# Fetching the next block's tokens a block early, and storing the output in half-row pieces

## The chip, the cores and the metric

The kernel runs on the eight cores of one Trainium2 chip, each core with its own share of the batch. The time is device microseconds (us) of the slowest core. Differences of over 2% count as faster or slower.

## What is computed

One layer of a hybrid decoder, on 2048 new prompt tokens and 128 sampled tokens for each core. Cut to what matters here:

```python
h = x + 0.5 * _swiglu(_rmsnorm(x, norm_ffn1), w_ffn1_gu, w_ffn1_down)
u = _rmsnorm(h, norm_mix)
proj = u @ w_in
...   # convolution, SSD (chunks of 128, state carried along), pooling branch
h = h + (g[:, :, 0] * a_branch + g[:, :, 1] * b_branch) @ w_o
h = h + 0.5 * _swiglu(_rmsnorm(h, norm_ffn2), w_ffn2_gu, w_ffn2_down)
pg = jax.nn.sigmoid((_rmsnorm(h, norm_ple) @ w_ple_gate).astype(jnp.float32)).astype(x.dtype)
h = h + pg * (p @ w_ple)
...
y_prompt = _rmsnorm(hp, norm_final)
y_sample = _rmsnorm(hs, norm_final)
```

x is (8, 2048, 1024) for the prompt and (128, 8, 1024) for the samples, in float32; a core has one prompt sequence (`xp`, 2048 rows of 1024) and 128 sample rows (`xs`).

## The kernel before

A core works in blocks: four prompt blocks of T = 512 tokens (blocks 0 to 3), then one sample block of 128 tokens (block 4). `block` does them one after the other: `load_tokens`, the first `ffn`, the `mixer`, the second `ffn`, `ple`, a last `rmsnorm` into `yfin`, `store_tokens`. Blocks 0 to 3 hand on the SSM state `S`, the convolution tail and the pooling tail; nothing else of a block is used by the next.

Activations lie feature-major in `h` (128 features on the partitions, eight chunks, tokens along the row). The rows in memory are token-major, so both ends of a block transpose on TensorE (PE). `load_tokens` takes 128 rows (a tile, 512 KB) at a time with one DMA from the SP queue into one of two staging buffers `xst`, transposes it in eight 128x128 pieces into two PSUM banks (`tr`, recorded at L246) and has ScalarE (ACT) copy one bank and VectorE (DVE) the other into `h`. `store_tokens` does the reverse for a tile of 128 tokens: four transposes into a bank and an ACT copy, four more and a DVE copy, both into one `xst` buffer of 128x1024, and one DMA of 512 KB to `yp`. Loads and stores take the same two buffers in turn (`xst_rr`); so do the sample block's pooling loads. `load_tokens` serves the small per-layer input too, with the buffers `pst`.

`tmp()` hands out one of three 128x512 float32 buffers `tmpA` in turn; the SwiGLU halves, the gates and `ple` use them for the result of an ACT function (L259) that DVE multiplies with a PSUM bank.

Weights (bf16) go through four slots `wsl` of 1 MB. In block 0 the Pool queue loads them from the float32 inputs, cast on the way, and the SP queue writes each slot to a scratch tensor `wscr`; in later blocks the Pool queue loads them from `wscr`. A load waits until PE has finished with what the slot held, and in block 0 until its scratch write has left it.

Each engine runs its instructions in program order. `Prog.add` gives an instruction semaphore waits for the writer of what it reads and for the readers of what it overwrites. A DMA takes one of 12 semaphores of its queue in turn and waits for the DMA that had it last (12 issues earlier). All DMA issues stand at L289, all matmuls at L243, transposes at L246, ACT functions at L259, copies at L280 (ACT) and L282 (DVE).

Of the kernel before, what the change touches and what calls it, by code (L numbers as in the profile page):

```python
# [11 lines left out]
T = 512  # L12
NCH = T // 128
NBLK = 2048 // T
# [6 lines left out]
DO_SAMPLE = True  # L21
# [180 lines left out]
def build(debug=False):  # L202
# [4 lines left out]
    def din(name, shape):  # L207
        return nc.dram_tensor(name, list(shape), F32, kind="ExternalInput").ap()

    def dout(name, shape):  # L210
        return nc.dram_tensor(name, list(shape), F32, kind="ExternalOutput").ap()

    xp = din("xp", [2048, 1024]); xs = din("xs", [128, 1024])
    ssm0 = din("ssm0", [16, 32, 64, 128]); conv0 = din("conv0", [48, 4096]); pool0 = din("pool0", [16, 15, 1024])
    pp = din("pp", [2048, 256]); psm = din("psm", [128, 256])
# [8 lines left out]
    yp = dout("yp", [2048, 1024]); ys = dout("ys", [128, 1024])  # L224
# [3 lines left out]
    def sb(name, shape, dt=F32, n=1):  # L228
        t = es.enter_context(nc.sbuf_tensor("sb_" + name, list(shape), dt))
        return Buf(t, n)  # L230
# [6 lines left out]
    def psum():  # L237
        b = banks[bank_rr[0] % 8]
        bank_rr[0] += 1
        return b  # L240
# [4 lines left out]
    def tr(out, in_, ident):  # L245
        P.add('pe', lambda e: e.transpose(out.ap, in_.ap, ident.ap), [in_, ident], [out])  # L246
# [31 lines left out]
    def cp(eng, out, in_):  # L278
        if eng == 'act':
            P.add('act', lambda e: e.copy(out.ap, in_.ap), [in_], [out])  # L280
        else:
            P.add(eng, lambda e: e.tensor_copy(out.ap, in_.ap), [in_], [out])  # L282
# [4 lines left out]
    def dma(q, out, in_, is_out=False, slow=False):  # L287
        kw = {'allow_slow_non_contiguous': True} if slow else {}
        P.add(q, lambda e: e.dma_start(out=out.ap, in_=in_.ap, **kw), [in_], [out], dma=True, is_out=is_out)  # L289
# [12 lines left out]
    def Vb(b, ap=None, i=0):  # L302
        return V(b.t[:] if ap is None else ap, b.r[i])
# [78 lines left out]
    h = sb("h", [128, 8, T], F32, 8)  # L382
# [8 lines left out]
    xst = [sb("xst%d" % i, [128, 1024]) for i in range(2)]  # L391
    xst_rr = [0]
# [30 lines left out]
    def tmp():  # L423
        b = tmpA[tmp_rr[0] % 3]
        tmp_rr[0] += 1
        return b
# [33 lines left out]
    def ffn(w_gu, w_d, gname, n):  # L460
        rmsnorm(h, 8, 1024, gname, 0, xn, n)
        for jt in range(0, NF, 4):
            nf = min(4, NF - jt)
            wg = load_w([(w_gu[:, jt * 128:(jt + nf) * 128], 8, 0)])
            wu = load_w([(w_gu[:, DFF + jt * 128:DFF + (jt + nf) * 128], 8, 0)])
            for f in range(nf):
                pg = psum(); pu = psum()
                for k in range(8):
                    mm(V(pg.t[:, 0:n], pg.r[0]), V(wg.t[:, k, f * 128:(f + 1) * 128], wg.r[0]), V(xn.t[:, k, 0:n], xn.r[k]),
                       start=(k == 0), stop=(k == 7))  # L470
                for k in range(8):
                    mm(V(pu.t[:, 0:n], pu.r[0]), V(wu.t[:, k, f * 128:(f + 1) * 128], wu.r[0]), V(xn.t[:, k, 0:n], xn.r[k]),
                       start=(k == 0), stop=(k == 7))
                sg = tmp()
                act(V(sg.t[:, 0:n], sg.r[0]), V(pg.t[:, 0:n], pg.r[0]), AF.Silu)
                tt('dve', V(hid.t[:, jt + f, 0:n], hid.r[jt + f]), V(pu.t[:, 0:n], pu.r[0]), V(sg.t[:, 0:n], sg.r[0]), ALU.mult)

        def ev(m, psv):
            stt(V(h.t[:, m, 0:n], h.r[m]), psv, 0.5, V(h.t[:, m, 0:n], h.r[m]), ALU.mult, ALU.add)
        linear(w_d, NF, 0, 1024, hid, n, ev)  # L480

    def load_tokens(dram_rows, dst, ncols_tok, nchunk_feat, stage_bufs, to_bf16):
        ntok = dram_rows.shape[0]
        for i in range(ntok // 128):
            st = stage_bufs[xst_rr[0] % 2]
            xst_rr[0] += 1
            F = nchunk_feat * 128
            dma('sp', V(st.t[:, 0:F], st.r[0]), V(dram_rows[i * 128:(i + 1) * 128, :]))
            for k0 in range(0, nchunk_feat, 4):
                nk = min(4, nchunk_feat - k0)  # L490
                ps = psum()
                for k in range(nk):
                    tr(V(ps.t[:, k * 128:(k + 1) * 128], ps.r[0]), V(st.t[:, (k0 + k) * 128:(k0 + k + 1) * 128], st.r[0]), Vb(ident_f))
                eng = 'act' if (k0 // 4) % 2 == 0 else 'dve'
                cp(eng, V(dst.t[:, k0:k0 + nk, i * 128:(i + 1) * 128], *dst.r[k0:k0 + nk]),
                   V(ps.t[:, 0:nk * 128].rearrange("p (k t) -> p k t", k=nk), ps.r[0]))

    def store_tokens(src, dram_rows, n):
        for i in range(n // 128):
            st = xst[xst_rr[0] % 2]  # L500
            xst_rr[0] += 1
            for k0 in range(0, 8, 4):
                ps = psum()
                for k in range(4):
                    tr(V(ps.t[:, k * 128:(k + 1) * 128], ps.r[0]), V(src.t[:, k0 + k, i * 128:(i + 1) * 128], src.r[k0 + k]), Vb(ident_f))
                cp('act' if k0 == 0 else 'dve', V(st.t[:, k0 * 128:(k0 + 4) * 128], st.r[0]), V(ps.t[:, :], ps.r[0]))
            dma('sp', V(dram_rows[i * 128:(i + 1) * 128, :]), V(st.t[:, :], st.r[0]), is_out=True)

    PV = max(15 + T, 16 * 23)
    assert PV == 527  # L510
# [464 lines left out]

    blk_ctr = [0]

    def block(x_rows, p_rows, y_rows, n, sample, first, last):
        cur_blk[0] = blk_ctr[0]
        blk_ctr[0] += 1  # L980
        w_idx[0] = 0
        load_tokens(x_rows, h, n, 8, xst, False)
        ffn(w_gu1, w_d1, "g_ffn1", n)
        mixer(n, sample, first, last)
        ffn(w_gu2, w_d2, "g_ffn2", n)
        ple(p_rows, n)
        rmsnorm(h, 8, 1024, "g_final", 0, yfin, n)
        store_tokens(yfin, y_rows, n)

    nblk = NBLK if PROMPT_BLOCKS is None else PROMPT_BLOCKS  # L990
    for blk in range(nblk):
        rows = slice(blk * T, (blk + 1) * T)
        block(xp[rows, :], pp[rows, :], yp[rows, :], T, False, blk == 0, blk == NBLK - 1)
    if DO_SAMPLE:
        block(xs, psm, ys, 128, True, False, False)

# [62 lines left out]
```

How the kernel before makes its waits and increments, by code:

```python
        def run(e, eng):  # L133
            for i in self.ins[e]:
                for key, d in i.waits.items():
                    sem = sems[key[1]] if key[0] == 'c' else dsems[key[1]][key[2]]
                    eng.wait_ge(sem, d.val)
                bi = i.fn(eng)
                if i.dma:
                    bi.then_inc(dsems[e][i.slot], 16)
                elif i.signal:
                    bi.then_inc(sems[e], 1)
            if e == 'sp':
                done = {}
                for d in outs:
                    k = (d.eng, d.slot)
                    done[k] = max(done.get(k, 0), d.val)
                for (q, j), v in done.items():
                    eng.wait_ge(dsems[q][j], v)
```

## Time and profile before

| what | value |
|---|---|
| time, three runs | 4588.41 us median (4455.04, 4588.41, 4688.57) |
| the profiled execution | 4455.82 us, span of its slowest core (core 6) 4454.2 us |
| spans of the eight cores in it | 4408.4 to 4454.2 us |
| mean granted TensorE clock of a core | 0.753 to 0.765 |
| PE, DVE, ACT, POOL busy | 70%, 29%, 26%, 13% of the span |
| share of 16 DMA engines: software (Pool) queue, hardware (SP) queue | 31.8%, 12.8% |

The clock is the share of 2.4 GHz that TensorE was granted; 0.50 is 1.2 GHz. The span is that from the first to the last instruction of the core; 1.6 us of the execution's time lie outside it.

### The profile page before, as it was taken

What the parts mean: (1) busy time and instruction counts of PE and PEld (TensorE: products, weight loads), DVE (VectorE), ACT (ScalarE), POOL (GpSimd) and SP (SyncE); (2) the same over time, 40 slices, a digit from 0 to 9 for tenths busy, and PEclk for the clock granted to TensorE, in tenths of its full rate; (3) what the DMA queues carried; (4) which work ended last, traced back from release to release, by engine and by line L of the source; (5) the groups of instructions that cost most, each with busy time, mean ns of one, the idle gap of its engine ahead of it and who ended that gap; (6) DMA issues with size and microseconds to landing.
All of it is one profiled execution on the core that took longest, in us unless ns stands there. A gap on an engine that the chain in (4) does not pass through costs nothing.

```text
span 4454.2 us, 47566 instructions; the slowest of 8 cores (4408.4 to 4454.2 us)
## 1 busy us (share of the span) xinstructions
PE 3138.7 (70%) x14461; PEld 1542.2 (35%) x14461; DVE 1311.6 (29%) x2507; ACT 1164.4 (26%) x2274; POOL 572.7 (13%) x1258
## 2 busy tenths in 40 slices
PE   6857877778687789786877988537775985323436
PEld 2323333333333334343333443213332444323335
DVE  2133332122333322323333232213330232434342
ACT  1124431122144411313443122114430221111212
POOL 1022210000121100002220000011200001100001
PEclk8777768878777699897767998757667986656567
DMA  9944359983111133331101333791029544233246
GB/s 187 185 70 85 62 100 179 194 191 118 68 44 42 53 111 131 113 118 48 43 29 68 141 135 124 42 37 39 29 59 65 134 144 157 88 94 88 88 140 219
DMA packets 237012, 452.26 MB, mean 102 GB/s; under 512 B 56222, under 2 KB 180542, under 8 KB 203470
## 3 DMA queue, kind: packets, MB, share of 16 engines
q0 software_dynamic: 130016, 325.44, 31.8%
q1 hardware_dynamic: 106750, 123.78, 12.8%
q8 instruction: 125, 2.05, 0.2%
q14 instruction: 121, 0.99, 0.1%
HBM read 421.38 MB, written 93.63 MB: 116 GB/s over the span
## 4 chain that ended last, share of the span: by engine, by line
PE 58%; DMA 18%; DVE 10%; issue 6%; ACT 4%; another core or an unknown queue 2%; SPq 1%; DVEq 0%; ACTq 0%; POOL 0%; POOLq 0%
PE bank L243 48%; DMA sb_wsl<-wscr 5%; PE bank L814 5%; PE bank L246 5%; DMA sb_wsl<-w_gu 3%; DMA sb_arena<-ssm 2%; DMA sb_arena<-conv 2%; DMA sb_wsl<-w_d 2%; DVE sb_arena L276 2%; DMA sb_wsl<-w_in 1%; DVE sb_ck_yo L837 1%; DVE sb_arena L262 1%; ACT sb_arena L259 1%; DVE sb_arena L858 1%
## 5 line engine op out<-in xcount | busy, mean ns | idle before, releaser
L243 PE MATMUL bank<-sb_xn,sb_wsl 128*128 128x512 bf16 (+1 forms) x6720 | 1461.5, 381 | 215.3 <-DMA sb_wsl<-wscr 96.4
L243 PEld LDWEIGHTS bank<-sb_xn,sb_wsl 128*128 128x128 bf16 x6720 | 664.6, 108 | 1012.3 <-issue 496.7
L243 PE MATMUL bank<-sb_arena,sb_wsl 128*128 128x512 bf16 (+1 forms) x2880 | 602.9, 371 | 237.2 <-DMA sb_wsl<-wscr 172.7
L243 PEld LDWEIGHTS bank<-sb_arena,sb_wsl 128*128 128x128 bf16 x2880 | 275.9, 104 | 549.0 <-issue 332.3
L259 ACT ACTIVATE sb_tmpA<-bank 128x512 f32<-128x512 f32 (+1 forms) x340 | 181.1, 533 | 997.1 <-PE bank L243 980.2
L262 DVE TENSOR_TENSOR sb_arena<-bank,sb_tmpA 128x512 bf16<-128x512 f32 (+3 forms) x260 | 159.1, 612 | 827.8 <-PE bank L243 617.2
L289 POOL DMA_DIRECT2D sb_wsl<-wscr x296 | 179.9, 608 | 1696.2 <-PE bank L243 1654.7
L270 POOL TENSOR_SCALAR sb_arena<-sb_ident_b,sb_vec 128x128 bf16<-128x128 bf16 x512 | 228.2, 446 | 189.0 <-ACT sb_ck_B_tm L280 104.8
L814 PE MATMUL bank<-sb_dt_acs,sb_ident_f 32*128 32x512 f32 (+1 forms) x320 | 250.9, 877 | 0.0
L246 PE MATMUL bank<-sb_ident_f,sb_arena 128*128 128x128 f32 (+1 forms) x432 | 89.5, 377 | 228.5 <-DMA sb_arena<-ssm 102.7
L280 ACT CAST sb_arena<-bank 128x512 bf16<-128x512 f32 (+1 forms) x209 | 105.2, 503 | 497.4 <-PE bank L243 381.4
L243 PE MATMUL bank<-sb_arena,sb_ones_b 128*128 128x512 bf16 (+1 forms) x280 | 99.5, 424 | 180.6 <-ACT sb_arena L259 175.9
L259 ACT ACTIVATE sb_ck_W<-bank,sb_tm 128x128 bf16<-128x128 f32 x544 | 193.9, 367 | 84.2 <-PE bank L814 48.0
L259 ACT ACTIVATE sb_arena<-sb_h 128x512 bf16<-128x512 f32 (+1 forms) x200 | 102.2, 558 | 416.7 <-PE bank L243 270.4
L259 ACT ACT_TABLE_LOAD x121 | 155.2, 1283 | 181.6 <-PE bank L243 169.4
L246 PE MATMUL bank<-sb_ident_f,sb_S 128*128 128x128 f32 x240 | 79.3, 399 | 156.2 <-DVE sb_S L276 156.2
L837 DVE TENSOR_TENSOR sb_ck_yo<-bank,sb_tm 128x256 f32<-128x256 f32 x136 | 57.8, 425 | 362.8 <-PE bank L243 362.8
L243 PE MATMUL bank<-sb_arena 128*128 128x512 bf16 (+2 forms) x776 | 163.9, 367 | 0.9 <-DVE sb_arena L282 0.8
L246 PEld LDWEIGHTS bank<-sb_ident_f,sb_arena 128*128 128x128 f32 (+1 forms) x432 | 76.7, 203 | 242.2 <-issue 241.8
L276 DVE SCALAR_TENSOR_TENSOR sb_h<-bank,sb_h 128x512 f32<-128x512 f32 (+1 forms) x80 | 49.0, 612 | 340.2 <-PE bank L243 339.7
L262 DVE TENSOR_TENSOR sb_ck_W<-sb_ck_W,sb_ck_CBm 128x512 bf16<-128x512 bf16 (+1 forms) x160 | 98.8, 625 | 159.8 <-ACT sb_ck_W L259 153.2
L259 ACT ACTIVATE sb_arena<-sb_arena 128x512 bf16<-128x512 f32 (+1 forms) x112 | 49.9, 485 | 335.0 <-DVE sb_arena L262 302.9
(122 smaller groups left out, 2642.7 us busy)
## 6 DMA issues: line engine op xcount, KB each, us to landing
sb_wsl<-wscr POOLq DMA_DIRECT2D x208, 1024.0 KB, 6.5
wscr<-sb_wsl SPq DMA_DIRECT2D x52, 1024.0 KB
sb_wsl<-wscr POOLq DMA_DIRECT2D x48, 512.0 KB, 6.3
sb_wsl<-w_gu POOLq DMA_DIRECT2D x20, 1024.0 KB, 25.3
o_ssm_s<-sb_arena SPq DMA_DIRECT2D x16, 1024.0 KB
sb_wsl<-wscr POOLq DMA_DIRECT2D x16, 768.0 KB, 5.8
sb_xst<-xp SPq DMA_DIRECT2D x16, 512.0 KB
sb_wsl<-w_d POOLq DMA_DIRECT2D x8, 1024.0 KB, 29.4
```

The source lines that it names most:

```text
L243: P.add('pe', lambda e: e.matmul(out.ap, lhsT.ap, rhs.ap, start=start, stop=stop), [lhsT, rhs], [out])
L246: P.add('pe', lambda e: e.transpose(out.ap, in_.ap, ident.ap), [in_, ident], [out])
L259: P.add('act', lambda e: e.activation(out.ap, in_.ap, func, **kw), rd, [out])
L262: P.add(eng, lambda e: e.tensor_tensor(out.ap, in0.ap, in1.ap, op), [in0, in1], [out])
L270: P.add(eng, lambda e: e.tensor_scalar(out.ap, in0.ap, a1, a2, op0, op1), rd, [out])
L276: P.add('dve', lambda e: e.scalar_tensor_tensor(out.ap, in0.ap, a, in1.ap, op0, op1), rd, [out])
L280: P.add('act', lambda e: e.copy(out.ap, in_.ap), [in_], [out])
L289: P.add(q, lambda e: e.dma_start(out=out.ap, in_=in_.ap, **kw), [in_], [out], dma=True, is_out=is_out)
L814: P.add('pe', (lambda ps, lhs: lambda e: e.matmul(ps.t[:, 0:n], lhs, dtb["acs"].t[:, 0:n], start=False, stop=True))(ps, lhs), [ident_f.r[0 ...
L837: P.add('dve', (lambda yo_, pso, c, hs: lambda e: e.tensor_tensor(yo_.t[:, :].rearrange("p (h d) -> p h d", h=4), pso.t[:, 0:256].rearrang ...
L858: P.add('dve', (lambda s0, ps, b0_: lambda e: e.tensor_tensor(s0.t[:, b0_:b0_ + 2, :, :], s0.t[:, b0_:b0_ + 2, :, :], ps.t[:, 0:512].rearr ...
```

## The change

While a block works, the first two tiles of the next block's tokens (one, for the sample block) are already fetched into `xst`: `block` calls `prefetch_x` right behind its own `load_tokens`, and the next `load_tokens` skips as many loads (`npre`). `load_tokens` chooses its buffer by the tile's number instead of the shared counter. `store_tokens` no longer uses `xst`: each bank of 128x512 goes into a `tmpA` buffer and is stored with a DMA of its own (256 KB, half of each of 128 rows), so a prompt block has eight stores instead of four.

```diff
-    def load_tokens(dram_rows, dst, ncols_tok, nchunk_feat, stage_bufs, to_bf16):
+    def load_tokens(dram_rows, dst, ncols_tok, nchunk_feat, stage_bufs, to_bf16, npre=0):
         ntok = dram_rows.shape[0]
         for i in range(ntok // 128):
-            st = stage_bufs[xst_rr[0] % 2]
-            xst_rr[0] += 1
+            st = stage_bufs[i % 2]
             F = nchunk_feat * 128
-            dma('sp', V(st.t[:, 0:F], st.r[0]), V(dram_rows[i * 128:(i + 1) * 128, :]))
+            if i >= npre:
+                dma('sp', V(st.t[:, 0:F], st.r[0]), V(dram_rows[i * 128:(i + 1) * 128, :]))
...
+    def prefetch_x(dram_rows):
+        ntile = min(2, dram_rows.shape[0] // 128)
+        for i in range(ntile):
+            dma('sp', V(xst[i].t[:, 0:1024], xst[i].r[0]), V(dram_rows[i * 128:(i + 1) * 128, :]))
+        return ntile
+
     def store_tokens(src, dram_rows, n):
         for i in range(n // 128):
-            st = xst[xst_rr[0] % 2]
-            xst_rr[0] += 1
             for k0 in range(0, 8, 4):
                 ps = psum()
                 for k in range(4):
                     tr(...)
-                cp('act' if k0 == 0 else 'dve', V(st.t[:, k0 * 128:(k0 + 4) * 128], st.r[0]), V(ps.t[:, :], ps.r[0]))
-            dma('sp', V(dram_rows[i * 128:(i + 1) * 128, :]), V(st.t[:, :], st.r[0]), is_out=True)
+                st = tmp()
+                cp('act' if k0 == 0 else 'dve', V(st.t[:, 0:512], st.r[0]), V(ps.t[:, :], ps.r[0]))
+                dma('sp', V(dram_rows[i * 128:(i + 1) * 128, k0 * 128:(k0 + 4) * 128]), V(st.t[:, 0:512], st.r[0]), is_out=True)
...
-        load_tokens(x_rows, h, n, 8, xst, False)
+        load_tokens(x_rows, h, n, 8, xst, False, npre=npre_x[0])
+        npre_x[0] = prefetch_x(next_x) if next_x is not None else 0
```

The SP queue between block 0 and block 1, before (`d_sp9` and the like are the semaphores of DMAs of this queue, `s_pe`, `s_act`, `s_dve` those of the engines):

```order
L289 DMA yp<-sb_xst0 128x1024 [waits s_dve,d_sp7]
L289 DMA yp<-sb_xst1 128x1024 [waits s_dve,d_sp8]
L289 DMA yp<-sb_xst0 128x1024 [waits s_dve,d_sp9]
L289 DMA yp<-sb_xst1 128x1024 [waits s_dve,d_sp10]
L289 DMA sb_xst0<-xp 128x1024 [waits d_sp9]
L289 DMA sb_xst1<-xp 128x1024 [waits d_sp10]
L289 DMA sb_xst0<-xp 128x1024 [waits d_sp11,s_pe,d_sp1]
L289 DMA sb_xst1<-xp 128x1024 [waits d_sp0,s_pe,d_sp2]
```

The same place of the SP queue in the changed kernel:

```order
L289 DMA yp<-sb_tmpA2 128x512 [waits s_act,d_sp9]
L289 DMA yp<-sb_tmpA0 128x512 [waits s_dve,d_sp10]
L289 DMA yp<-sb_tmpA1 128x512 [waits s_act,d_sp11]
L289 DMA yp<-sb_tmpA2 128x512 [waits s_dve,d_sp0]
L289 DMA yp<-sb_tmpA0 128x512 [waits s_act]
L289 DMA yp<-sb_tmpA1 128x512 [waits s_dve]
L289 DMA yp<-sb_tmpA2 128x512 [waits s_act,d_sp3]
L289 DMA yp<-sb_tmpA0 128x512 [waits s_dve,d_sp4]
L289 DMA sb_xst0<-xp 128x1024 [waits s_pe,d_sp5]
L289 DMA sb_xst1<-xp 128x1024 [waits s_pe,d_sp6]
L289 DMA sb_xst0<-xp 128x1024 [waits d_sp5,s_pe,d_sp7]
L289 DMA sb_xst1<-xp 128x1024 [waits d_sp6,s_pe,d_sp8]
```

Before, all four loads of block 1 stand behind the stores and the first two wait for stores to leave the buffers. Now the first two loads in this place are tiles 2 and 3 of block 1, which wait for PE alone (its transposes of tiles 0 and 1), and the last two are tiles 0 and 1 of block 2.

ACT at the same place, before, from the copies of `yfin` to those into `h`:

```order
L280 COPY sb_xst0<-bank4 128x512 [waits s_pe,d_sp11]
L280 COPY sb_xst1<-bank6 128x512 [waits s_pe,d_sp0]
L280 COPY sb_xst0<-bank0 128x512 [waits s_pe,s_dve,d_sp7]
L280 COPY sb_xst1<-bank2 128x512 [waits s_pe,s_dve,d_sp8]
L280 COPY sb_h<-bank4 128x4x128 [waits s_pe]
```

And in the changed kernel:

```order
L280 COPY sb_tmpA2<-bank4 128x512 [waits s_pe]
L280 COPY sb_tmpA1<-bank6 128x512 [waits s_pe]
L280 COPY sb_tmpA0<-bank0 128x512 [waits s_pe,s_dve,d_sp10]
L280 COPY sb_tmpA2<-bank2 128x512 [waits s_pe,s_dve,d_sp0]
L280 COPY sb_h<-bank4 128x4x128 [waits s_pe]
```

The four copies of ACT stand where they stood; two of them wait for a store as before, now for one of half the size that went out three stores earlier.

The SP queue at the start of block 0 in the changed kernel:

```order
L289 DMA sb_xst0<-xp 128x1024
L289 DMA sb_xst1<-xp 128x1024
L289 DMA sb_xst0<-xp 128x1024 [waits d_sp9,s_pe]
L289 DMA sb_xst1<-xp 128x1024 [waits d_sp10,s_pe,d_sp0]
L289 DMA sb_xst0<-xp 128x1024 [waits d_sp11,s_pe,d_sp1]
L289 DMA sb_xst1<-xp 128x1024 [waits d_sp0,s_pe,d_sp2]
L289 DMA wscr<-sb_wsl0 128x4096 [waits d_pool4,d_sp3]
```

The fifth and sixth loads are new here: they wait for PE's transposes of tiles 2 and 3, and the scratch writes of the weights, 70 in the first ffn and what follows, stand behind them.

## Rows read from the trace of the kernel before

**Rows 1.** The profile's page: the span, the engines' busy time, and its chain that ended last.

```profile
span 4454.2 us, 47566 instructions; the slowest of 8 cores (4408.4 to 4454.2 us)
PE 3138.7 (70%) x14461; PEld 1542.2 (35%) x14461; DVE 1311.6 (29%) x2507; ACT 1164.4 (26%) x2274; POOL 572.7 (13%) x1258
PE 58%; DMA 18%; DVE 10%; issue 6%; ACT 4%; another core or an unknown queue 2%; SPq 1%; DVEq 0%; ACTq 0%; POOL 0%; POOLq 0%
```

**Rows 2.** The view of the waits: all of the span, then from 10 to 30 us.

```profile
PE bank L246 <- DMA sb_xst<-xp: 54.6, 14, 12.3
...
PE bank L246 <- DMA sb_xst<-xp: 20.2, 3, 12.3
```

**Rows 3.** The chain from block 0 to block 1: start us, us, what.

```profile
997.95 2.73 DMA yp<-sb_xst
...
1002.26 2.99 DMA yp<-sb_xst
...
1005.32 5.04 DMA sb_xst<-xp
...
1012.66 3.63 DMA sb_xst<-xp
```

**Rows 4.** Timeline there: start us, us, engine, instruction [idle before, and its releaser].

```profile
996.24 0.34 SPq L289 DMA_DIRECT2D yp<-sb_xst  x1
1003.81 0.34 SPq L289 DMA_DIRECT2D sb_xst<-xp  x1
1008.06 1.94 PE L246 MATMUL bank<-sb_ident_f,sb_xst 128*128 128x128 f32 x8 [7.91 <-DMA sb_xst<-xp]
1016.63 1.94 PE L246 MATMUL bank<-sb_ident_f,sb_xst 128*128 128x128 f32 x8 [0.89 <-DMA sb_xst<-xp]
```

**Rows 5.** Timeline there: the copies of a bank for the first, second and last half.

```profile
992.74 0.58 ACT L280 COPY sb_xst<-bank 128x512 f32<-128x512 f32 x1 [3.65 <-PE bank L246]
995.42 0.69 DVE L282 COPY sb_xst<-bank 128x512 f32<-128x512 f32 x1 [0.77 <-PE bank L246]
1001.44 0.69 DVE L282 COPY sb_xst<-bank 128x512 f32<-128x512 f32 x1 [0.52 <-ACT sb_xst L280]
1032.64 0.60 ACT L259 ACTIVATE sb_tmpA<-bank 128x512 f32<-128x512 f32 x1
```

**Rows 6.** Timeline at the third and the last boundary.

```profile
2667.22 6.24 SPq L289 DMA_DIRECT2D yp<-sb_xst  x4
2687.81 1.77 PE L246 MATMUL bank<-sb_ident_f,sb_xst 128*128 128x128 f32 x8 [0.49 <-DMA sb_xst<-xp]
3657.95 1.94 PE L246 MATMUL bank<-sb_ident_f,sb_xst 128*128 128x128 f32 x8 [8.23 <-DMA sb_xst<-xs]
3660.07 0.69 DVE L282 COPY sb_h<-bank 128x512 f32<-128x512 f32 x1 [6.96 <-PE bank L246]
```

**Rows 7.** The Pool queue's weight loads around the first boundary (timeline).

```profile
981.38 1.14 POOL L289 DMA_DIRECT2D sb_wsl<-wscr  x2 [9.29 <-PE bank L243]
1045.43 0.53 POOL L289 DMA_DIRECT2D sb_wsl<-wscr  x1 [62.92 <-PE bank L243]
```

**Rows 8.** Windows in block 0: PE, PEld, DVE, ACT, POOL busy (count), PEclk, DMA share, GB/s.

```profile
20.00:30.00 10.00, 4.67 (x19) 3.27 (x20) 3.90 (x11) 3.49 (x7) 0.00 (x0) 0.66 1.08 268
30.00:40.00 10.00, 6.73 (x13) 1.35 (x14) 5.39 (x8) 3.26 (x6) 0.00 (x0) 0.51 1.08 168
50.00:60.00 10.00, 10.00 (x48) 4.51 (x46) 2.08 (x3) 1.47 (x3) 1.75 (x2) 1.00 0.65 170
70.00:80.00 10.00, 0.73 (x3) 0.28 (x3) 0.00 (x0) 0.60 (x1) 0.00 (x0) 0.73 1.08 205
```

**Rows 9.** Timeline of block 0's start: first scratch write, last tile, first refill of a slot.

```profile
22.54 0.33 SPq L289 DMA_DIRECT2D wscr<-sb_wsl  x1
25.77 1.60 PE L246 MATMUL bank<-sb_ident_f,sb_xst 128*128 128x128 f32 x8 [0.47 <-DMA sb_xst<-xp]
53.15 0.88 POOL L289 DMA_DIRECT2D sb_wsl<-w_gu  x1 [41.08 <-PE bank L243]
```

**Rows 10.** Windows of the ffn's matmuls (PE busy, count, PEclk, DMA), then of all engines.

```profile
1036.00:1060.00 24.00, 24.00 (x93) 0.82 0.23 88
1871.00:1895.00 24.00, 24.00 (x113) 1.00 0.24 89
...
1750.00:1780.00 30.00, 30.00 (x140) 13.62 (x139) 3.46 (x5) 2.78 (x5) 3.18 (x6) 1.00 0.54 174
```

More of the change, by code:

```diff
@@ L976, in build, with block @@
     blk_ctr = [0]
-    def block(x_rows, p_rows, y_rows, n, sample, first, last):
+    npre_x = [0]
+    def block(x_rows, p_rows, y_rows, n, sample, first, last, next_x=None):
         cur_blk[0] = blk_ctr[0]
@@ L992, in build @@
         rows = slice(blk * T, (blk + 1) * T)
-        block(xp[rows, :], pp[rows, :], yp[rows, :], T, False, blk == 0, blk == NBLK - 1)
+        if blk + 1 < nblk:
+            nxt = xp[(blk + 1) * T:(blk + 2) * T, :]
+        else:
+            nxt = xs if DO_SAMPLE else None
+        block(xp[rows, :], pp[rows, :], yp[rows, :], T, False, blk == 0, blk == NBLK - 1, next_x=nxt)
     if DO_SAMPLE:
```

## The prediction

> **What bounds the kernel now.** I began with the page. PE is busy for 70% of the span, the chain that ended last runs over PE for 58% of it and over DMAs for 18% [rows 1]. So a change pays only where PE stands still, and what this one touches is the seam between two blocks, of which there are four. The view of the waits says how much lies there: PE waits 54.6 us for `xp` tiles, 20.2 us of them in the first 30 us of the program, where nothing can be fetched earlier. The other three seams thus hold 34.4 us [rows 2]. The last one, where the sample tokens come in, has a wait of 8.2 us of its own [rows 6]. No more than 42.6 us, 1% of the span, is there for this change to take directly, and that settles most of the question before any detail.
>
> The chain at the first seam shows why they are there: store of tile 1 (2.73 us to landing), two copies, store of tile 3 (2.99 us), load of tile 1 (5.04 us), its transposes, load of tile 3 (3.63 us) [rows 3]. Two buffers are shared between stores and loads, and each link waits for the last. From the issue of the first store at 996.24 to the end of the last transposes at 1016.63 + 1.94 = 1018.57 the seam takes 22.3 us [rows 4]. At the third seam it is 2689.58 - 2667.22 = 22.4 us [rows 6]. I take the second to be like them.
>
> Does anything else bound the seam? The weights do not: the Pool queue put the last two of the four slots' loads out at 981.38, and the next one waits for PE until 1045.43, well into the next ffn [rows 7]. So what the seam loses, the whole block behind it gets.
>
> **A prompt seam after the change.** I name the halves of the four output tiles h0 to h7; ACT copies the even ones and DVE the odd ones. The ring is `tmpA`, three buffers, so h3 waits for the store of h0, h4 for that of h1, and so on. The trace has no store of 256 KB. The stores of 512 KB in the chain take 2.73 and 2.99 us; a half-size one can take no longer, so 3.0 is one end. The other end is half of the 2.73, some 1.4 us, if all of it went by bytes; since the loads of 512 KB also need 3.6 to 5.0 us and never look like pure bytes, I take 2.6, nearer to the measured stores.
>
> With 2.6 and the copies' 0.58 and 0.69 us [rows 5]: h0 is copied at 993.3 and its store is out by 993.5; h1 is copied at 996.1 and out at 996.2, landed at 998.8; h2 follows at 996.9; h3 (buffer of h0) goes out at 997.9 and lands at 1000.5; h4 is copied once h1 has landed, out at 999.7, landed at 1002.3; h7, in h4's buffer, is copied by 1003.1 and out at 1003.2. Before, the last copy ended at 1001.44 + 0.69 = 1002.1. So the ring of three makes the last store some 1 us later. PE does not wait for that: it has the fetched tiles 0 and 1 and begins on them at about 1000.2, behind the last transpose of `yfin`, and is done at 1003.8. Tiles 2 and 3 stand behind h7's store on the SP queue, so they go out at 1003.3 and 1003.7. Loads issued near each other took 1008.06 - 1003.81 = 4.25 us and 5.04 us [rows 3, 4]. That makes tile 2 ready at 1007.6, tile 3 at about 1009.0, and the last transposes end at 1011.0 (1.94 us a tile). The seam is then 14.8 us instead of 22.3: a gain of 7.5 us. At the slow end (3.0 us for a store, and 6 us for tile 3, as it shares the DMA engines with tile 2 and h7) the end is 1012.6, a gain of 6.0. At the fast end (1.4 us, 3.63 us for a load) it is about 1009, a gain of 9.5. **Three seams: 22 us, between 18 and 28.**
>
> The Trainium skill speaks against splitting a store ("DMA: Bandwidth & Descriptors", in the section on the anatomy of one DMA): a transfer has a constant part of about 2 us, and only the rest goes by bytes; its table of rules says to merge many small transfers. An estimate from that page is that a half store is 0.6 us shorter than a whole one, so about 2.2 us here. With that the gain of a seam would be about 7.8 us in place of 7.5. Those stores go by another queue than the page's fit, and no row here shows one of 256 KB.
>
> **The sample seam.** PE can begin on `xs` right behind the last transposes of `yfin`, about 8 us before 3657.95. But `h` is complete only when DVE has copied its half, and DVE stands on h7 until about 3653.9 (as above, 7.1 us behind the first store at 3646.73), so that copy ends near 3654.6 where it now ends at 3660.07 + 0.69 = 3660.76 [rows 6]. Gain 6.2 us, between 5.5 and 8.2 (the whole wait). The pooling load that is now queued behind `xs` must still wait for its transposes, but PE needs it only in the mixer, 80 us on.
>
> **Block 0.** Here the change adds work to a stage that is short of DMA: the two tiles for block 1, 1.05 MB, go out as soon as tiles 2 and 3 are transposed, by 27.4 us, when the DMA engines are fully busy [rows 8, 9]. At the 168 to 268 GB/s of these rows they take 3.9 to 6.2 us of them. The engines fall to a share of 0.65 in the window from 50 us, as PE frees a slot only at 53.15 us; that gap, some 3.5 us, swallows part of the delay. PE stands still for the weights from 70 to 80 us, so what is left reaches it. I take a loss of 3 us, between 6 and a gain of 1 (a later scratch write leaves the engines to the weight loads that PE waits for). The first scratch write is queued behind the new loads and moves from 22.5 to about 27.5 us; the slot that it frees is wanted only at 53.15 us, so this costs nothing.
>
> **The rest.** Eight issues instead of four for each block on the SP queue cost 0.34 us each, beside PE's work, and are in the sum above. The first three SwiGLU results need the buffers of h5 to h7, at 1032.64 us before and about 1025 now, and those stores have landed at about 1006: nothing, and a store would have to take 20 us to change that. At the very end the last tile goes out in halves: 0 to 1 us gained, 0.5 taken.
>
> **The sum.** 22 + 6.2 - 3 + 0.5 = 26 us, between 18 + 5.5 - 6 = 18 and 28 + 8.2 + 1 + 1 = 38. Against the profiled execution that is 4455.8 - 26 = 4430 us. The median of the three runs is 133 us above that execution and the three are 234 us apart, nine times the effect; I make the forecast against the median, 4588.4 - 26 = 4562 us, 0.6%. About 2%, 92 us, is what a measurement of this kernel can tell from no change.
>
> **The rivals.**
> (A) The cover is less than I think: the three-buffer ring paces the seam. For it: three buffers for eight halves, and each turn costs a store's landing. Against: two buffers for four whole tiles paced it before. If a half store under the traffic of eight cores took 4.5 us, h7 would go out at about 1007 and the seam gain would fall to 3 or 4 us; total 10 us, 4578 us.
> (B) It does what it says, and the weight stage gives it all back: block 0 loses its 6 us, and each block starts sooner but meets a weight load that isn't there, so that PE waits in the ffn instead of at the seam. Against: the slots are full at the seam [rows 7]. Only the sample block, where PE waits for weights soon after, could do this. Total 5 us or less, 4584 us.
> (C) It ends slower. The place is the dense ffn stage behind a seam, the mechanism the granted clock. At 0.82 PE does 93 of its matmuls in 24 us, at 1.00 it does 113 [rows 10], so a stretch that falls from the one to the other takes 22% longer. There are eight windows of 30 us at full clock in block 1, of which one is shown [rows 10], 240 us, and such stages in three blocks. The gain of 26 us is gone when 120 us of these 720 change level, and 2% slower needs 540 us. For it: the first stage behind the first seam does stand at 0.82, and the cores differ by 45.8 us in span with the same work [rows 1]. Against: the change removes 7 us of idle in 800, the dense stages stay as they are. If a third of the stages changed level, 240 x 0.22 = 53 us would be lost, net 27 us slower, 4615 us. On this the Trainium skill says ("TensorE: Matmul & The Clock Gate", the part on the clock gate) that a current limiter takes a die to 13/16 of the clock while three of its cores run dense matmuls. By that rule, cores that reach the ffn together would lose more; the row at 0.82 agrees with the level.
> (D) More than forecast: the full 42.6 us, because tiles 2 and 3 come in time too. It would need their loads ahead of the stores; they are behind them. 4546 us.
>
> **How the numbers follow.** The forecast (18 to 38 us gained) has 0.70, (A) 0.08, (B) 0.07, (C) 0.10 in all of which 0.03 is over 2%, (D) 0.02; another 0.03 for effects I have no mechanism for. Faster by over 2% would need twice what the seams hold, or a shift of the clock the good way: 0.04. Slower by over 2%: 0.04. Within 2%: 0.92. The range has to hold the time of a new median, whose level may be that of the lowest or of the highest of the three runs: from 4455 - 38 = 4417 to 4688.6 - 10 = 4679 us.
>
> **What would show it.** In the changed kernel the wait of PE for `xp` tiles should fall from 54.6 to about 32 us, with one of 3 to 4 us at each seam, for tile 2; the seam should take some 17.5 us from h0's store at 993.5 to the last transposes (14.8 from the point used above). ACT and DVE should wait for `yp` stores of about 2.6 us. `xs` should cost PE no wait. In block 0 the ffn should end up to 6 us later. I would be wrong in the mechanism if PE stood as long at the seams, and in the sign if the mean clock fell by 0.01 or more: of a clock of 0.76 that is 1.3%, some 41 of PE's 3138.7 busy us [rows 1], more than the whole gain.

## The result, and the profile after

| | before | after |
|---|---|---|
| median of 39 runs each | 4485.45 us | 4449.98 us |
| lowest run | 4432.34 us | 4407.65 us |
| ratio after to before | | 0.9952, 95% interval 0.9932 to 0.9972 |
| spans of the profiled execution, mean of 8 cores | 4439.6 us | 4409.5 us |
| slowest core in it | 4454.2 us | 4427.0 us |
| mean clock of a core | 0.753 to 0.765 | 0.757 to 0.764 |

The change makes the kernel faster by 0.48%, between 0.28 and 0.68%: some 21 us, 13 to 30. That is far under 2%, and with so many runs it is clear of zero all the same. Medians include executions in which a die runs at a lower clock; the ratio compares those that were not disturbed, and so do the comparisons below.

The page of the kernel after. Its lines answer to [rows 1]: PE's busy time is the same to 2 us (core 6 there, core 3 here), so most of the time came out of PE's idle time.

```profile
span 4427.0 us, 47622 instructions; the slowest of 8 cores (4387.2 to 4427.0 us)
PE 3137.1 (71%) x14461; PEld 1535.5 (35%) x14461; DVE 1310.5 (30%) x2507; ACT 1165.4 (26%) x2274; POOL 571.8 (13%) x1258
PE 57%; DMA 20%; DVE 11%; issue 6%; ACT 5%; another core or an unknown queue 0%; SPq 0%; DVEq 0%; POOL 0%; ACTq 0%; POOLq 0%
```

The view of the waits, for all of the span and, in the last line, from 10 to 30 us (the first two lines answer to [rows 2]). PE's wait for `xp` tiles went from 54.6 to 37.0 us, from 14 waits to 6, and the wait for `xs` is no longer in the list. 19.8 us of the 37.0 are those of the program's start, so 17.2 us are left at three seams, 5.7 us each.

```profile
PE bank L246 <- DMA sb_xst<-xp: 37.0, 6, 12.2
ACT sb_tmpA L280 <- DMA yp<-sb_tmpA: 13.5, 7, 3.5
DVE sb_tmpA L282 <- DMA yp<-sb_tmpA: 6.5, 5, 1.5
...
PE bank L246 <- DMA sb_xst<-xp: 19.8, 3, 12.2
```

The first seam in the timeline (start us, us, engine, instruction, idle before and its releaser); it answers to [rows 4, 5].

```profile
992.40 0.59 ACT L280 COPY sb_tmpA<-bank 128x512 f32<-128x512 f32 x1 [3.60 <-PE bank L246]
993.11 10.76 SPq L289 DMA_DIRECT2D yp<-sb_tmpA  x8
999.87 2.04 PE L246 MATMUL bank<-sb_ident_f,sb_xst 128*128 128x128 f32 x16
1002.08 0.59 ACT L280 COPY sb_tmpA<-bank 128x512 f32<-128x512 f32 x1 [3.48 <-DMA yp<-sb_tmpA]
1002.72 0.69 DVE L282 COPY sb_tmpA<-bank 128x512 f32<-128x512 f32 x1 [3.27 <-ACT sb_tmpA L280]
1004.02 8.47 SPq L289 DMA_DIRECT2D sb_xst<-xp  x4
1008.39 3.65 PE L246 MATMUL bank<-sb_ident_f,sb_xst 128*128 128x128 f32 x16 [6.48 <-DMA sb_xst<-xp]
```

PE goes from the last transposes of `yfin` straight into those of the two fetched tiles at 999.87. It is through with them in 2.0 us, then stands still for 6.48 us: the loads of tiles 2 and 3 go out at 1004.02, behind the eighth store, and both are there when PE goes on. Before, a single tile took it 1.94 us [rows 4]. The granted clock tells why (windows: PE, PEld, DVE, ACT and POOL busy, clock, DMA share, GB/s; the first tile of before, then the two fetched and the two late tiles of after):

```profile
1008.00:1010.00 2.00, 1.94 (x8) 1.57 (x8) 0.00 (x0) 0.58 (x1) 0.00 (x0) 0.50 0.64 225
```

```profile
999.87:1001.91 2.04, 2.04 (x17) 1.80 (x16) 0.00 (x0) 0.00 (x0) 0.00 (x0) 0.94 0.45 169
1008.39:1012.04 3.65, 3.65 (x16) 3.24 (x16) 0.69 (x1) 1.21 (x3) 0.00 (x0) 0.50 0.20 55
```

In before PE had waited 7.91 us when its first tile came, and worked on it at 0.50, the 1.2 GHz level. In after it came straight from the transposes of `yfin` and did the fetched tiles at 0.94, nearly all at the 2.4 GHz level; behind the wait of 6.48 us it was at 0.50 again. So the change takes two things from a seam. As means of the eight cores and the three prompt seams, PE's waits for `xp` fell from 11.7 to 6.3 us, and its busy time with the 32 transposes of `xp` tiles from 7.4 to 5.5 us, at a mean clock of 0.76 in place of 0.54.

From ACT's first copy to the end of the transposes the seam takes 1012.04 - 992.40 = 19.6 us, and took 1018.57 - 992.74 = 25.8 us.

To compare kernels over all cores I measure a seam from ACT's first copy of `yfin` to DVE's first product into `xn`, and a block between two seams. Means of the eight cores of the profiled executions, in us:

| | start to seam 1 | seams 1, 2, 3 | blocks 1, 2, 3 | sample seam | last block |
|---|---|---|---|---|---|
| before | 982.3 | 32.7, 32.9, 32.4 | 804.0, 800.3, 943.3 | 20.1 | 791.8 |
| after | 984.4 | 25.8, 25.6, 24.6 | 803.9, 801.5, 941.9 | 13.1 | 788.9 |

The seams shrink by 6.9, 7.3, 7.7 and 7.0 us, 28.9 in all; block 0 grows by 2.1 us; blocks 1 to 3 differ by 0.3 us in sum; the last block is 2.9 us shorter. That is the 30 us between the mean spans. A prompt seam's 7.3 us are the 5.4 us of waiting and the 1.9 us of faster transposes. The seams come out alike in the other kernels below; the rest of this sum does not. Between kernels that do the same work there, or nearly so, the start of seam 1 lies anywhere from 976 to 990 us, block 3 (with the tail stores of before) takes 941 to 978 us, and the last block 789 to 794 us. So neither the 2.1 us of block 0 nor the 2.9 us of the last block is shown to come from the change, and it is partly luck that the mean spans differ by no more than the seams. The ratio of all runs says 21 us, with 30 at the edge of its interval.

### The profile page after: what moved, and what is told of

It reads as the page before. It is cut to its first block, busy times and chain, and to the rows that moved or that the text cites. A ratio compares the mean times of both kernels' runs of the same rounds, so it can differ in the third digit from the quotient of the medians.

```text
span 4427.0 us, 47622 instructions; the slowest of 8 cores (4387.2 to 4427.0 us)
## 1 busy us (share of the span) xinstructions
PE 3137.1 (71%) x14461; PEld 1535.5 (35%) x14461; DVE 1310.5 (30%) x2507; ACT 1165.4 (26%) x2274; POOL 571.8 (13%) x1258
## 3 DMA queue, kind: packets, MB, share of 16 engines
q0 software_dynamic: 130016, 325.44, 31.3%
q1 hardware_dynamic: 109198, 123.78, 13.2%
## 4 chain that ended last, share of the span: by engine, by line
PE 57%; DMA 20%; DVE 11%; issue 6%; ACT 5%; another core or an unknown queue 0%; SPq 0%; DVEq 0%; POOL 0%; ACTq 0%; POOLq 0%
PE bank L243 47%; DMA sb_wsl<-wscr 6%; PE bank L819 5%; PE bank L246 4%; DMA sb_wsl<-w_gu 4%; DMA sb_arena<-ssm 2%; DMA sb_wsl<-w_d 2%; DMA sb_arena<-conv 2%; DMA sb_wsl<-w_in 2%; DVE sb_arena L276 2%; DVE sb_ck_yo L842 1%; DVE sb_arena L625 1%; ACT sb_arena L259 1%; DVE sb_arena L262 1%; DVE sb_arena L863 1%
```

## The experiments

Ten kernels beside before and after, one of them profiled under two labels. Each ratio is to runs of before on the same chip; the first four, the next four and the last two kernels ran on three different chips.

| kernel | seams 1, 2, 3 | sample seam | block 3 | end of block 0's first ffn | ratio, 95% interval |
|---|---|---|---|---|---|
| before | 32.7, 32.9, 32.4 | 20.1 | 943.3 | 201.2 | 1 |
| after | 25.8, 25.6, 24.6 | 13.1 | 941.9 | 205.9 | 0.9952 (0.9932 to 0.9972) |
| split only | 32.1, 32.3, 31.3 | 19.9 | 963.2 | 199.6 | 1.0026 (0.9999 to 1.0053) |
| whole-row stores | 26.2, 25.2, 24.9 | 13.1 | 957.2 | 203.1 | 0.9963 (0.9930 to 0.9997) |
| fetch behind the ffn | 26.2, 25.9, 25.2 | 13.5 | 964.3 | 198.5 | 0.9955 (0.9924 to 0.9985) |
| four tiles | 18.2, 17.7, 17.5 | 13.0 | 974.9 | 203.7 | 0.9907 (0.9867 to 0.9946) |
| ring of seven | 24.0, 25.0, 23.3 | 11.6 | 950.9 | 202.9 | 0.9946 (0.9914 to 0.9977) |
| more traffic in block 0 | 25.7, 26.2, 24.7 | 12.7 | 942.8 | 204.3 | not timed |
| four tiles, ring of seven | 17.8, 17.6, 17.3 | 11.5 | 940.9 | 197.2 | 0.9890 (0.9852 to 0.9928) |
| tails in rows | 26.0, 25.4, 25.0 | 12.6 | 796.8 | 205.1 | 0.9596 (0.9562 to 0.9631) |
| place without bytes, twice | 26.1, 25.6, 25.1; 26.1, 25.6, 24.6 | 13.2; 13.0 | not read; 977.6 | 200.5; 200.8 | not timed |
| all together | 17.9, 17.0, 17.7 | 11.5 | 799.9 | 200.0 | 0.9554 (0.9505 to 0.9603) |

"End of block 0's first ffn" is the start of DVE's last product into `h` there, mean of eight cores.

**Split only.** `block` fetches nothing ahead.

```diff
-        npre_x[0] = prefetch_x(next_x) if next_x is not None else 0
+        npre_x[0] = 0
```

> The half-row stores through tmpA stay, nothing is fetched ahead: all four token loads go out behind the last store and no longer wait for a store to land. Measured from ACT's first copy of yfin to DVE's first product into xn, a seam took 32.7 us before and 25.3 us with the whole change (means of the eight cores, three prompt seams); the sample seam 20.1 and 13.1. If the fetching brings the gain (my theory), the prompt seams come to 29 to 32 us and the sample seam to 18 to 20 us, and the kernel gains 2 to 10 us on before (ratio 0.998 to 1.000). If decoupling loads from stores brings it (the rival), the seams come to 26 to 27 us and the ratio to 0.995 to 0.996.

The prompt seams lose 0.6 to 1.1 us, the sample seam 0.2 us. Two waits of this kernel:

```profile
PE bank L246 <- DMA sb_xst<-xp: 53.4, 12, 12.1
...
PE bank L246 <- DMA sb_xst<-xs: 8.4, 1, 8.4
```

PE waits as long as before for `xp` and `xs` [rows 2, 6], and the 32 transposes of a seam take it 7.3 us at a clock of 0.53, nearly as before (means). So the fetching earns the gain, and the decoupling of loads from stores by itself does not. I had expected a ratio of up to 1.000; at 1.0026, with 1.000 just inside its interval, no gain is shown, and block 3 is 20 us longer than in the profile of before. That is a difference in a block that the change leaves alone; the run on the tails below says where it can come from.

**Whole-row stores.** Fetching as in the change, but a tile is stored with one DMA from one of two buffers (memory of `y1` and `BmA`).

```diff
+            st = outb[out_rr[0] % 2]
+            out_rr[0] += 1
...
-                st = tmp()
-                cp('act' if k0 == 0 else 'dve', V(st.t[:, 0:512], st.r[0]), V(ps.t[:, :], ps.r[0]))
-                dma('sp', V(dram_rows[i * 128:(i + 1) * 128, k0 * 128:(k0 + 4) * 128]), V(st.t[:, 0:512], st.r[0]), is_out=True)
+                cp('act' if k0 == 0 else 'dve', V(st.t[:, k0 * 128:(k0 + 4) * 128], st.r[0]), V(ps.t[:, :], ps.r[0]))
+            dma('sp', V(dram_rows[i * 128:(i + 1) * 128, :]), V(st.t[:, :], st.r[0]), is_out=True)
```

> Two tiles are fetched ahead as in the change, but the output is stored in whole rows of 512 KB from two buffers of its own (memory that the mixer uses). If the size of the stores is of no account (my theory), the seams are within 1 us of the change's (25.3 us prompt, 13.1 us sample) and the ratio to before is that of the change, 0.993 to 0.997. If the half-row pieces earn part of the gain, the seams are 2 us or more longer; if they cost something (a rule against splitting), they are 1 us or more shorter.

All four seams are within 0.4 us of the change's, and so are the parts: 6.5 us of waiting and 5.5 us of transposes at a clock of 0.76. The half-row pieces neither earn nor cost time; what they do is let the stores use `tmpA`, so that `xst` is free for the fetch.

**Fetch behind the ffn.** `prefetch_x` moves behind the first `ffn`.

```diff
-        npre_x[0] = prefetch_x(next_x) if next_x is not None else 0
         ffn(w_gu1, w_d1, "g_ffn1", n)
+        npre_x[0] = prefetch_x(next_x) if next_x is not None else 0
```

> The two tiles are fetched behind the first ffn of a block instead of ahead of it, so that in block 0 they do not share the DMA engines with the weights. The seams stay at 25.3 and 13.1 us in either theory. If the fetch costs block 0 its 3 us (my term of the sum), the end of block 0's first ffn comes 2 to 6 us sooner than with the change and the ratio to before is some 0.0007 lower than the change's. If that traffic was hidden, block 0 is within 1 us of the change's.

The first ffn ends 7.4 us sooner than with the change, 2.7 us sooner than before. Before fetches nothing either, so this time scatters by some 2 us or more from kernel to kernel, and one pair says little; the groups below say more. The ratio, 0.9955, can't tell 3 us.

**Four tiles.** Two tiles are fetched behind the first ffn and two behind the mixer, these into the memory of `pooled2` (`x4()` is the list of the four buffers).

```diff
-        load_tokens(x_rows, h, n, 8, xst, False, npre=npre_x[0])
-        npre_x[0] = prefetch_x(next_x) if next_x is not None else 0
+        load_tokens(x_rows, h, n, 8, x4(), False, npre=npre_x[0])
         ffn(w_gu1, w_d1, "g_ffn1", n)
+        npre_x[0] = prefetch_x(next_x, 0, 2) if next_x is not None else 0
         mixer(n, sample, first, last)
+        npre_x[0] = prefetch_x(next_x, 2, 4) if next_x is not None else 0
```

> All four tiles are fetched ahead, two behind the first ffn, two behind the mixer (into memory of pooled2, free by then). PE then waits for no tile at a seam, where the change left 5 to 6.5 us of waiting. If that wait is all that is left of the loads (my theory), the three prompt seams shrink by 4 to 5 us more, to 20 to 21 us, the sample seam stays at 13.1 us, and the kernel is at 0.991 to 0.993 of before. If the copies behind the stores' ring of three set the end (the rival), the seams stay above 23 us.

The seams shrink by another 7.5 us each, more than the 5.7 us of waiting that were left. The waits of this kernel, and its second seam in the chain (start us, us, what):

```profile
PE bank L246 <- DMA sb_xst<-xp: 12.2, 1, 12.2
...
ACT sb_tmpA L280 <- DMA yp<-sb_tmpA: 10.4, 6, 3.1
DVE sb_tmpA L282 <- DMA yp<-sb_tmpA: 8.7, 5, 2.8
```

```profile
1803.33 7.45 PE bank L246 x53
...
1811.20 0.69 DVE sb_h L282
...
1811.98 0.70 DVE sb_h L282
...
1812.78 0.70 DVE sb_h L282
...
1813.58 0.70 DVE sb_h L282
```

Only the one wait at the program's start is left. PE transposes 53 pieces without a pause, and DVE's copies into `h` end the seam. My expected 20 to 21 us counted the waits and left out the clock: as means of all cores and prompt seams the wait of 6.3 us is gone, and the 32 transposes of `xp` tiles take 3.8 us at 1.00 where the change had 5.5 us at 0.76. That is 8.0 us together, of which 7.5 us reach the end of the seam.

**Ring of seven.** The stores go round seven half-row buffers.

```diff
-                st = tmp()
+                st = oring[oring_rr[0] % 7]
+                oring_rr[0] += 1
```

> The change as it is, but the half-row stores go round seven buffers instead of three (the three tmpA and memory of y1 and BmA), so that only the eighth half waits for a store. With three buffers the last store went out 10 us behind the first at the seams of the change, and the loads of tiles 2 and 3 are queued behind it. If that ring paces the seam (rival A of the prediction), the last store goes out 1 to 3 us sooner and the prompt seams are 1 to 3 us shorter than the change's 25.3 us (from ACT's first copy of yfin to DVE's first product into xn), the sample seam 1 us shorter than 13.1 us. If the ring is of no account, the seams stay within 0.5 us. The ratio to before is 0.992 to 0.996 either way.

In the slowest core no copy waits for a store any more; in five of the others one does, for 1.1 us. The prompt seams lose 1.8, 0.6 and 1.3 us, the sample seam 1.5. The last store goes out 7.8, 8.1 and 7.2 us behind the first (means of the eight cores, seams 1 to 3), where it was 9.8, 9.0 and 8.6 us with the change. So rival (A) names a real cost, and a small one: 1.2 us a prompt seam, 5 us in all.

**Four tiles and the ring.** Both edits.

> Four tiles fetched ahead, as in the run before that had a prompt seam of 17.8 us, and the ring of seven store buffers. There the chain at a seam ran over PE's transposes and then over four copies of DVE into h that stood behind its last copy for a store. With the ring they start sooner: the prompt seams should come to 16 to 17 us, the sample seam from 13.0 to 11 to 12.5 us, the ratio to before to 0.988 to 0.992. If PE's transposes alone set the end, the seams stay at 17.5 us or more.

The prompt seams stay at 17.6 us (17.8 with three buffers), against my 16 to 17: the rival holds, and PE's transposes set the end. Once nothing is loaded at the seam, the ring is of no account there. The sample seam, with one tile, gains its 1.5 us.

**More traffic in block 0.** Four more loads of 512 KB, all of the same 128 rows, behind the two fetches, in block 0 alone.

```diff
+        if cur_blk[0] == 0:
+            for b_ in (big_y1, big_bm, big_p0, big_p1):
+                dma('sp', V(b_.t[:, 0:1024], b_.r[0]), V(next_x[0:128, :]))
```

> The change with four more loads of 512 KB (the first tile of the next block's tokens, into memory that nobody reads) behind the two fetches in block 0 alone: 3.1 MB extra at the start of block 0 instead of 1.05 MB. The last products into h of block 0's first ffn begin at 201.2 us before and at 205.9 us with the change (means of eight cores); with the fetch behind the ffn they begin at 198.5 us. If the extra bytes delay the weights at the DMA engines' 190 GB/s (my theory), they begin 8 to 12 us later than with the change, at 214 to 218 us. If such traffic finds room in the gaps, they begin at 205 to 209 us.

204.3 us, against the change's 205.9: in this one execution two more MB cost nothing, where I had 8 to 12 us. Between 30 and 50 us the DMA engines moved 279 GB/s where the change moved 223 and before 174 (means of eight cores). Plain copies ride beside the casting weight loads; they do not simply take the engines' 190 GB/s away from them.

**Place without bytes.** The fetch behind the ffn, and in block 0 two DMAs of one row in the place of the change's fetches.

```diff
+        if cur_blk[0] == 0:
+            for i in range(2):
+                dma('sp', V(xst[i].t[0:1, 0:1024], xst[i].r[0]), V(next_x[i * 128:i * 128 + 1, :]))
```

> The two tiles are fetched behind the first ffn, and in block 0 two DMAs of one row (4 KB) each stand where the change has its two fetches, with the same waits. So the scratch writes of the weights are held back as in the change, without its 1.05 MB. The last products into h of block 0's first ffn began at 202.9 to 205.9 us (mean 204.3) in the five kernels that fetch there, and at 197.2 to 203.7 us (mean 200.0) in the five that do not; each is a mean of eight cores. If the place on the queue costs the 4 us, this kernel comes to 203 to 206 us; if the bytes do (although two more MB cost nothing), to 197 to 201 us.

> The same kernel once more, as a second sample of a time that scatters by some 2 us from kernel to kernel: 203 to 206 us if the place costs, 197 to 201 us if the bytes do.

200.5 and 200.8 us. Of the first execution, 4561 us in all, only this start is used. The five kernels that fetch at block 0's start stand at 204.3 us (202.9 to 205.9), the eight executions that do not at 200.2 us (197.2 to 203.7). So the fetch costs block 0's first ffn some 4 us, and not by its place on the queue. That the next two MB cost nothing speaks against a price by bytes as well. What in the first MB costs the 4 us stays open. And they do not show at the end of the block: seam 1 starts at 981.1 us in the five kernels that fetch early (976.2 to 984.4) and at 982.0 us in the seven others (977.3 to 989.6; that execution left out).

**Tails in rows.** In block 3 the pooling and convolution tails are transposed on PE and stored from two buffers.

```diff
-                for k in range(8):
-                    dma('sp', V(o_pool_p[:, k * 128:(k + 1) * 128].rearrange("t p -> p t")), V(ptail.t[:, k, :], ptail.r[k]), is_out=True, slow=True)
...
-            for k in range(32):
-                dma('sp', V(o_conv_p[:, k * 128:(k + 1) * 128].rearrange("t p -> p t")), V(ctail.t[:, k, :], ctail.r[k]), is_out=True, slow=True)
+            ps = psum()
+            for t_ in range(3):
+                tr(V(ps.t[0:32, t_ * 128:(t_ + 1) * 128], ps.r[0]), V(ctail.t[:, :, t_], *ctail.r), Vb(ident_f))
+            cp('act', V(cso.t[0:32, 0:3, :], cso.r[0]), V(ps.t[0:32, 0:384].rearrange("k (t p) -> k t p", t=3), ps.r[0]))
+            for t_ in range(3):
+                dma('sp', V(o_conv_p[t_:t_ + 1, :].rearrange("o (k p) -> (o k) p", p=128)), V(cso.t[0:32, t_, :], cso.r[0]), is_out=True)
```

> The change, and in block 3 the pooling and convolution tails (15 x 1024 and 3 x 4096 floats) are transposed on PE and stored in rows of 512 B and more, in 4 DMAs instead of 40 of single floats. Between the third and the fourth seam PE waited 147 to 166 us for weights from wscr in the kernel before, and the length of that block differed by 10 to 30 us between kernels in which nothing of it differs. If the scattered stores are what holds the weight loads up (my theory), those waits fall under 30 us, block 3 comes to some 800 us as blocks 1 and 2 instead of 930 to 975 us, and the ratio to before is 0.955 to 0.97. If they are not, block 3 stays above 900 us and the ratio at 0.995.

Block 3 falls from 942 to 797 us, and the kernel to 0.9596 of before. PE's wait for weights from `wscr` in block 3, first core 6 of before, then core 3 of this kernel:

```profile
PE bank L243 <- DMA sb_wsl<-wscr: 158.9, 11, 77.7
```

```profile
PE bank L243 <- DMA sb_wsl<-wscr: 27.6, 5, 22.3
```

The kernel before has the same 27.6 us in its block 1, so next to nothing of the excess is left. Where the 158.9 us lay is seen in two stretches of core 6 of before. From 2849 to 2990 us the eight stores of the pooling tail are under way (issues; PE's wait; the window's busy times, clock, DMA share, GB/s; packets, MB and share of the SP queue; a weight load's us to landing):

```profile
2849.48 138.42 SPq L289 DMA_DIRECT2D o_pool_p<-sb_ptail  x8
PE bank L243 <- DMA sb_wsl<-wscr: 107.4, 6, 77.7
2850.00:2990.00 140.00, 32.53 (x125) 12.39 (x123) 24.68 (x30) 10.48 (x17) 16.38 (x38) 0.60 1.36 23
q1 hardware_dynamic: 13808, 0.06, 81.2%
sb_wsl<-wscr POOLq DMA_DIRECT2D x2, 1024.0 KB, 32.7
```

From 3330 to 3480 us those of the convolution tail are:

```profile
o_conv_p<-sb_ctail SPq DMA_DIRECT2D x32, 1.5 KB
PE bank L243 <- DMA sb_wsl<-wscr: 48.7, 4, 15.8
sb_wsl<-wscr POOLq DMA_DIRECT2D x12, 1024.0 KB, 19.7
```

A weight load of 1 MB took 32.7 us to land in the first stretch and 19.7 us in the second, with 6.5 us as the median of the span. So two thirds of PE's wait stood beside the eight stores of 7.5 KB (15,360 single floats), and a third beside the 32 of 1.5 KB (12,288 floats). The run changes both groups at once: that they are the cause is shown for the two together, and how it divides is read from the trace of before alone.

**All together.** Four tiles, the ring and the tails.

> Four tiles fetched ahead, the ring of seven, and the tails stored in rows: all that the runs before point to. The parts lie in different places and should add: ratio 0.9596 (the change with the tails in rows) and 8 us a prompt seam less, 1 us at the sample seam, 3 to 4 us in block 0: 0.951 to 0.956 of before, with block 3 at about 797 us. If the seams' gain is given back, for instance by a lower clock, the ratio stays at 0.957 to 0.96.

0.9554 (0.9505 to 0.9603): within the expected, but its interval overlaps that of the tails alone (0.9562 to 0.9631), so the step from 0.9596 is not shown by the times. The seams (17.5 us on average) and block 3 (799.9) show that both parts are there. It is the fastest of the kernels, some 4.5% ahead of before.

## Why the prediction was right or wrong

**The bound** of 42.6 us was not passed by this change, but it is no bound. It counted PE's waits at the seams and took the transposes behind them as fixed. The kernel with four tiles takes 44.6 us from the prompt seams and 7.1 us from the sample seam, 51.7 us, since PE's transposes got shorter too (7.4 to 3.8 us a prompt seam, with the clock from 0.54 to 1.00) when the waits ahead of them were gone.

**The seams**: 28.2 us forecast (22 + 6.2), 28.9 us measured, with the parts near to it (prompt 7.5 forecast, 6.9 to 7.7 measured; sample 6.2 and 7.0). That the prompt seams agree so well is partly luck, for three steps inside them were off. The whole 7.5 us were to come out of PE's waits; 5.4 us did. I had the wait for tile 2 at 3 to 4 us and another for tile 3; in the slowest core it was 5.2 to 6.5 us for tile 2 and none for tile 3, so that the wait for `xp` fell to 37.0 us where I had 32. The other 1.9 us came from a term that I held constant, 1.94 us for the transposes of a tile: the two fetched tiles took 2.0 us together, at a clock of 0.94 in place of 0.50, where I had 3.6. And of the stores' landing I took 2.6 us; the chain of the third seam shows 2.07 and 2.06 us, while at the first seam one took 4.28 us:

```profile
997.73 4.28 DMA yp<-sb_tmpA
```

```profile
2653.47 2.07 DMA yp<-sb_tmpA
...
2656.28 2.06 DMA yp<-sb_tmpA
...
2659.69 4.00 DMA sb_xst<-xp
```

(both fences are the chain of the kernel after: start us, us, what). From the first store to the last transposes I forecast 17.5 us; it was 1012.04 - 993.11 = 18.9.

By the estimate from the Trainium skill ("DMA: Bandwidth & Descriptors", anatomy of one DMA) a half store takes 0.6 us less than a whole one, about 2.2 us here. The trace agrees at the third seam, with 2.07 and 2.06 us against 2.73 and 2.99 us before [rows 3], and not for the one of 4.28. The Trainium skill's rule, in that page's table, to coalesce many small transfers made no difference to the time here: with whole rows the seams are the same.

**Block 0**: a loss of 3 us was forecast. The first ffn ends some 4 us later in the kernels that fetch there, but at the first seam no loss is shown (981.1 us against 982.0 us). The reason, bytes at 190 GB/s, is not what the runs show either, since three times the bytes cost no more.

**The rest**: 0.5 us forecast for the end. The last block is 2.9 us shorter in the one profile of after, but in the other kernels it takes 789 to 794 us, before's 791.8 among them; nothing is shown there.

**The sum**: 26 us forecast, 21 us by the ratio (13 to 30), 30 us by the two profiles. The sum had the direction and about the size of the effect, some of it through errors that made up for each other.

**The step that failed is the last one, from the sum to the time.** Two things in it. I set the forecast against the median of three runs, 4588.4 us. Over 39 runs before has a median of 4485.5 us, 103 us lower: the three held two that were high. So 4562 us was 112 us above what was measured, over four times the effect, and even above the later median of before: as a time it pointed the wrong way. The profiled execution was the better base: 4455.8 - 26 = 4430 us, against a median of 4450.0 us; that the profiled execution of after took 4428.6 us is luck, as close as that, since block 3 alone scatters by more than 30 us between profiles. And I said that about 2% is what a measurement can tell from no change. The interval of the ratio is 0.2% to each side, a tenth of that. A change of 0.6% is then not "the same": the sum had a sign, 18 to 38 us with all its bounds on one side, and the forecast should have been that it is faster by an amount that a measurement can show.

**The rivals.** (A) is there, at 1.2 us a seam in place of 4. (B) did not happen: blocks 1 to 3 are as long as before, and the last block is no longer. (C) did not either: PE is as busy as before, and the mean clock of the eight cores is 0.762 where it was 0.759. The stretch behind the first seam stood at 1.00 in the slowest core of after, 113 matmuls in 24 us, where it was 0.82 in that of before [rows 10].

```profile
1036.00:1060.00 24.00, 24.00 (x113) 10.88 (x111) 4.84 (x7) 4.18 (x7) 2.12 (x4) 1.00 0.47 176
```

All eight cores of after stood at 1.00 there; of before five did, and the others at 0.93, 0.82 and 0.81. It is one stretch in one execution of each, and nothing here shows that the change did it. Where the clock did matter is the seam itself, and it worked for the change. (D), all of the waiting gone, is what the kernel with four tiles does, and it is worth more than the waits themselves.

## What to carry to other kernels

A wait that shows at a block's seam tells most of what a prefetch can gain, and the loads that stay behind the stores on the same queue set what is left: 6.3 us a seam with two of four tiles fetched, none with four. Price the work behind the wait as well, at the clock that it will have: here the transposes took half the time once PE no longer stood still ahead of them. Look through the DMAs for small scattered ones before tuning the large ones: the wait that is put down to a weight load can belong to a store of a few KB. And forecast a small gain as a gain, against the profiled execution, when all the bounds of its sum lie on one side.

## What the hardware showed that I had not expected

- 40 stores of 7.5 and 1.5 KB, element by element, kept the DMA engines busy in two stretches of some 140 us each (shares of 1.36 and 1.14, at 23 and 70 GB/s). With them gone block 3 is 145 us shorter, and the kernel takes 3.6% less than with the change alone. The window of the first stretch stands above; this is the second, core 6 of before: PE, PEld, DVE, ACT and POOL busy, clock, DMA share, GB/s.

```profile
3330.00:3470.00 140.00, 86.08 (x347) 35.68 (x346) 21.98 (x32) 14.15 (x23) 5.29 (x10) 0.79 1.14 70
```

- Without those stores block 3 has the same length on all cores, to 7 us (793 to 800); with them it spreads over 929 to 956 us in before, and over 904 to 969 us in the kernel with four tiles and the ring. Much of what made the kernels' profiles hard to compare came from there.
- Eight transposes of a tile took 1.94 us at a granted clock of 0.50, behind a wait of 7.91 us, and sixteen took 2.04 us at 0.94, with no wait ahead of them.
- Plain loads of 2 MB beside casting weight loads cost the latter nothing that can be seen: between 30 and 50 us the engines moved 279 GB/s where they had moved 223.
